# The last output block added to the residual from PSUM, and one weight transfer cut into nine unequal ones

### Which function is being tuned?

```python
x = x + o @ w_out[l]
h = rms_norm(x, norm2_g[l])
g, u = jnp.split(h @ w_up[l], 2, axis=-1)      # w_up: 2048 x 11264
g = causal_dwconv(g, conv_w[l], conv_b[l])
x = x + (jax.nn.gelu(g, approximate=False) * u) @ w_down[l]    # w_down: 5632 x 2048, float32
```

### What was edited?

`dfold` and its ScalarE copy are dropped for the last block. In their place VectorE has a step `dlast`: it adds partitions 0 to 63 of the PSUM bank to the residual in two pieces of 256 columns, and then partitions 64 to 127. The last tile reports each of its two matmuls by itself. Besides, the pair that starts 24 tiles from the end (`APART`, the twelfth pair from the end and the last of the third block) is loaded by nine transfers of 1, 2, 4, 6, 8, 10, 12, 14 and 71 rows instead of one of 128; the first eight report to semaphores of their own, and TensorE waits for all nine before the pair.

```diff
--- before.py
+++ after.py
@@ -121,6 +121,12 @@
 TILES = DOWN_AT + COLS * DOWN_PAIRS
 
 
+APART = TILES - 24
+APART_ROWS = []
+for rows in (1, 2, 4, 6, 8, 10, 12, 14, 71):
+    APART_ROWS.append((sum(n for _, n in APART_ROWS), rows))
+
+
 OUT_PARTS = [(c, slice(c * BLK, (c + 1) * BLK)) for c in range(COLS - 1)]
 OUT_PARTS += [(COLS - 1, slice(n, n + BLK // 2)) for n in (D - BLK, D - BLK // 2)]
 
@@ -245,9 +251,8 @@
         put(at + 3, ("uturn", s))
         put(at + 4, ("gelu", s))
         put(at + 4.5, ("gate", s))
-    for n, (c, _) in enumerate(OUT_PARTS):
-        at = DOWN_AT + DOWN_PAIRS * (c + 1)
-        put(at + 1.5 if c < COLS - 1 else at - 0.25, ("dfold", n))
+    for c in range(COLS - 1):
+        put(DOWN_AT + DOWN_PAIRS * (c + 1) + 1.5, ("dfold", c))
 
     def prepared(i):
 
@@ -281,7 +286,7 @@
                 elif UP_AT <= i < DOWN_AT and (i - UP_AT) % (2 * PAIRS) == 2 * PAIRS - 1:
                     steps.append(("gevac", (i - UP_AT) // 16))
                 elif i >= DOWN_AT and (i - DOWN_AT) % DOWN_PAIRS == DOWN_PAIRS - 1:
-                    steps.append(("devac", (i - DOWN_AT) // DOWN_PAIRS))
+                    steps.append(("devac", (i - DOWN_AT) // DOWN_PAIRS) if i < TILES - 1 else ("dlast",))
             steps += beside[4 * i + q]
     return steps
 
@@ -695,6 +700,10 @@
                 src = w_up[(i - UP_AT) // 2]
             else:
                 src = w_down[(i - DOWN_AT) // 2]
+            if i == APART:
+                for n, (row, rows) in enumerate(APART_ROWS):
+                    sp.dma_start(w_two[slot_of[i]][row:row + rows], src[row:row + rows]).then_inc(x_in[n] if n < PAIRS else raw_in[landing_of[i]], 16)
+                return
             if landing_of[i] == landing_of[i + 1]:
                 sp.dma_start(w_two[slot_of[i]][:], src).then_inc(raw_in[landing_of[i]], 16)
                 return
@@ -1080,10 +1089,7 @@
                 act.wait_ge(pair_done, DOWN_AT + DOWN_PAIRS * (c + 1))
                 if c >= 2:
                     act.wait_ge(out_ready, c - 1)
-                for part_c, cols in OUT_PARTS:
-                    if part_c == c:
-                        cols = slice(cols.start % BLK, (cols.stop - 1) % BLK + 1)
-                        copy(d_nat[:, c % 2, cols], bank[(c + 1) % 2][:, cols], d_evac)
+                copy(d_nat[:, c % 2, :], bank[(c + 1) % 2][:], d_evac)
 
     @block.vector
     def _(dve):
@@ -1366,6 +1372,19 @@
                 dve.wait_ge(shared_full, shared_value)
                 cols = resid[0:OWN, OUT_PARTS[step[1]][1]]
                 v.tensor_tensor(cols, bank[shared][0:OWN, 0:cols.shape[1]], cols, ALU.add).then_inc(out_ready, 1)
+            elif kind == "dlast":
+
+                acc = bank[COLS % 2]
+                for half in range(2):
+                    dve.wait_ge(pair_done, TILES + half)
+                    for _, cols in OUT_PARTS[COLS - 1:]:
+                        sums = acc[OWN * half:OWN * (half + 1), cols.start % BLK:(cols.stop - 1) % BLK + 1]
+                        ins = v.tensor_tensor(resid[0:OWN, cols], sums, resid[0:OWN, cols], ALU.add)
+                        if half:
+                            ins.then_inc(out_ready, 1)
+                        else:
+                            linked(ins)
+                    settle()
 
     @block.tensor
     def _(pe):
@@ -1388,13 +1407,17 @@
                 pe.wait_ge(last_half_in, 16)
             elif part == 0:
                 pe.wait_ge(raw_in[landing_of[i]], 16 * use_of[i])
+                if i == APART:
+                    for n in range(PAIRS):
+                        pe.wait_ge(x_in[n], 32)
 
         def two_halves(i, b, lhs, first, last):
 
             for k in range(2):
                 loaded(i, k)
                 ins = nc.tensor.matmul(bank[b][OWN * k:OWN * (k + 1), :], lhs(k), tile_of(i)[:, k, :], start=first, stop=last)
-            ins.then_inc(pair_done, 1)
+                if k or i == TILES - 1:
+                    ins.then_inc(pair_done, 1)
 
         def own_rows(i, b, first, last, own_of):
```

### Where does the old version spend its time?

How to read it: one execution, slowest core, us unless ns; L and a number is a source line. 1 busy time by engine, 2 the same in 40 slices (tenths; PEclk the granted TensorE clock), 3 DMA queues, 4 the chain that set the end, 5 groups by cost and what they waited for, 6 DMA issues and landing times.

```text
span 666.7 us, 7187 instructions; the slowest of 8 cores (661.4 to 666.7 us)
## 1 busy us (share of the span) xinstructions
PE 622.8 (93%) x2820; PEld 287.8 (43%) x2820; DVE 192.3 (29%) x416; ACT 166.2 (25%) x337; POOL 54.4 (8%) x86
## 2 busy tenths in 40 slices
PE   5999999999987999999999999999999999985666
PEld 4777678772227893223333332333333333321111
DVE  3765779736658420023101110111011001000000
ACT  5866632522336530011211110111011101000000
POOL 2000001163632000100000000000000000000000
PEclk9999999999999999999999999999999999999999
DMA  7999926599999299999999999999999999999993
GB/s 223 295 313 336 335 74 212 174 315 309 325 329 299 110 304 347 322 334 323 338 343 343 335 335 337 333 345 326 342 336 342 336 339 339 347 326 341 339 336 125
DMA packets 40619, 202.69 MB, mean 304 GB/s; under 512 B 4816, under 2 KB 11744, under 8 KB 21578
## 3 DMA queue, kind: packets, MB, share of 16 engines
q1 hardware_dynamic: 39882, 200.66, 89.8%
q0 software_dynamic: 704, 1.58, 1.3%
HBM read 201.65 MB, written 0.57 MB: 303 GB/s over the span
## 4 chain that ended last, share of the span: by engine, by line
PE 73%; DMA 16%; DVE 3%; ACT 3%; SPq 2%; issue 2%; ACTq 0%; DVEq 0%
PE bank L1529 23%; PE bank L1396 14%; DMA w_two<-in_w_down 14%; PE bank L1403 8%; PE bank L1381 5%; PE bank L1382 5%; PE bank L1383 5%; PE bank L1412 4%; DMA x_raw<-in_xT 2%; PE bank L1695 2%; SPq L683 2%; PE bank L1552 1%; PE bank L1647 1%; PE bank L1437 1%; ACT w_hi L866 1%
## 5 line engine op out<-in xcount | busy, mean ns | idle before, releaser
L1529 PE MATMUL bank<-w_two,x2T 128*66 128x512 f32 x280 | 122.9, 594 | 0.0
L1396 PE MATMUL bank<-w_two,gated 128*64 128x512 f32 x296 | 69.0, 600 | 21.0 <-DMA w_two<-in_w_down 21.0
L1352 DVE SCALAR_TENSOR_TENSOR conv<-bank,conv_par,conv 128x64 f32<-128x64 f32 x88 | 18.9, 278 | 217.2 <-ACT conv L1065 216.8
L1396 PE MATMUL bank<-w_two,x2T 128*64 128x512 f32 x336 | 79.3, 601 | 0.0
L1381 PE MATMUL bank<-w_hi,acts_hi 128*128 128x512 f32 (+2 forms) x192 | 73.1, 381 | 0.9 <-DVE w_lo L1118 0.5
L1529 PEld LDWEIGHTS bank<-w_two,x2T 128*66 128x66 f32 x280 | 37.9, 138 | 82.8 <-issue 82.8
L1382 PE MATMUL bank<-w_lo,acts_hi 128*128 128x512 f32 (+2 forms) x192 | 71.6, 373 | 0.0
L1383 PE MATMUL bank<-w_hi,acts_lo 128*128 128x512 f32 (+2 forms) x192 | 71.1, 371 | 0.0
L1118 DVE TENSOR_TENSOR w_lo<-w_raw,w_hi 128x1024 fp32r<-128x1024 f32 (+1 forms) x40 | 45.3, 1146 | 16.5 <-ACT w_hi L866 16.3
L1396 PEld LDWEIGHTS bank<-w_two,gated 128*64 128x64 f32 x296 | 19.3, 136 | 69.2 <-DMA w_two<-in_w_down 35.3
L866 ACT ACTIVATE w_hi<-w_raw 128x1024 fp32r<-128x1024 f32 (+1 forms) x40 | 38.8, 990 | 28.5 <-PE bank L1383 26.3
(11 more groups left out here) (224 smaller groups left out, 625.1 us busy)
## 6 DMA issues: line engine op xcount, KB each, us to landing
w_two<-in_w_up SPq DMA_DIRECT2D x77, 1024.0 KB, 25.1
w_two<-in_w_down SPq DMA_DIRECT2D x37, 1024.0 KB, 30.5
w_raw<-in_w_in SPq DMA_DIRECT2D x32, 512.0 KB, 17.9
w_two<-in_w_out SPq DMA_DIRECT2D x15, 1024.0 KB, 18.3
w_two<-in_w_q SPq DMA_DIRECT2D x11, 1024.0 KB, 10.9
w_raw<-in_w_up SPq DMA_DIRECT2D x22, 512.0 KB, 23.1
w_two<-in_x_and_v SPq DMA_DIRECT2D x8, 1024.0 KB, 14.3
w_raw<-in_w_down SPq DMA_DIRECT2D x13, 512.0 KB, 31.9
```

The source lines that it names most:

```text
L1352: ins = v.scalar_tensor_tensor(conv[:, j, :], window, cp[:, tap:tap + 1], conv[:, j, :], ALU.mult, ALU.add)
L1396: ins = nc.tensor.matmul(bank[b][OWN * k:OWN * (k + 1), :], lhs(k), tile_of(i)[:, k, :], start=first, stop=last)
L1529: ins = nc.tensor.matmul(bank[b][0:ROWS, :], x2T[:, 2 * j + part, :], tile_of(i)[:, part, :], start=j == 0 and part == 0, stop=j == PAIRS ...
```

### How long did it take before?

| | |
|---|---|
| time, median of 3 | 675.17 us |
| span of the profiled execution, slowest core (core 2) | 666.7 us |
| spans of the 8 cores | 661.4 to 666.7 us |
| TensorE busy | 622.8 us, 93% |
| VectorE / ScalarE / GpSimd busy | 192.3 / 166.2 / 54.4 us |
| share of 16 DMA engines taken by the sync engine's queue | 89.8% |
| moved over the span | 202.69 MB, mean 304 GB/s |
| mean granted TensorE clock, share of full speed | 0.997 |

### What was expected?

The prediction took the last block as bound by its weights, the end set by the last DMA engine to finish. It summed 675.2 + 23.5 (rows) - 8.5 (hidden) + 1.0 (clock) - 1.0 (shorter end) = 690 us, range 683 to 700.

### What happened to the run time?

Slower: a run takes 3.0% more time than it did.

With the change the kernel takes 697.04 us (median of 4 runs, 693.81 to 718.32) against 675.86 us before on the same chip: ratio 1.0299, 95% interval 1.0276 to 1.0321.

The account below looks back on a forecast made before the run.

Parts of the forecast that it names:

- the price of the rows: In the cut pair: 71 rows, 582 KB, go through one DMA engine, which finishes about 23.5 us later.
- the clock: Before the last matmuls: TensorE idles and may start the rest at a lower clock, perhaps 1 us.
- what is hidden: At the end of the loads: engines do not end together, so 8.5 us of the loaded engine's delay is absorbed.
- a transfer uses as many engines as divide its rows: In the nine transfers: only engines dividing the rows evenly are used, so 71 rows, a prime, use one engine.
- an average engine: At the end of the loads: a loaded engine finishing some 6 us before the last would hide 6 us.
- The shorter end: End of the last block: dropping copy and folding matmul saves about 1.2 us, counted as 1.0 with four VectorE additions.

### Why the time rose, and what of the prediction held

The main cause is the transfer of 71 rows. It ran on one DMA engine of 16, and the end of the kernel waited for that engine: over the last ten microseconds of loads the DMA share was 0.07 at 28 GB/s. The rest of the 16 engines had nothing left to move, and the loaded one had gone on while they were dry. With the 71 rows cut in 64 and 7, and all else of the change kept, the loss fell from 20.3 to 4.2 us, so 16.1 us belong to it. With 40 and 31 rows, which leaves 31 on one engine, it was 11.1 us. The 690 us predicted had this cause right and are 6 to 7 us short; its errors partly offset each other: the price of the rows and the clock were put too high, but so was what is hidden, and the cost of the cut itself was left out.

- That a transfer uses as many engines as divide its rows held. The counts of small packets rose by 42 in the changed kernel and by 64, 52, 112 and 18 with 64 and 7 rows, 40 and 31, eight times 16, and 64, 25 and 39, which is what one packet per engine and transfer gives by this rule. The Trainium skill, "DMA: Bandwidth & Descriptors", section "Why a DMA increments its semaphore by 16 and not by 1", states it, and these traces agree. It also says that the lowest-numbered engines are used; the traces don't number the engines, so that the short pieces and the 71 rows met on the same one is not shown, and the rows per engine below suppose it.
- The price of the 71 rows was put at 23.5 us, from 24 to 26 GB/s for one engine. Where one engine worked alone a packet of 8 KB took 309 ns, which is 26.5 GB/s, so 71 rows are 21.9 us. This term was 1.6 us too large.
- The step that failed is the hiding. The prediction let 8.5 us be absorbed because the engines end up to ten microseconds apart, and took the loaded one for an early one. Taking 66 rows off it, 20.4 us at 309 ns, won back 16.1 us, so 4.3 us were hidden, less than the 6 us that the prediction gave to an average engine. The last 36 of them, 11.1 us, won back 9.2 us, and the 30 before, 9.3 us, won back 6.9 us. Whether the loaded engine was a late one, or its other rows went faster while the rest were dry, was not separated.
- A term was missing: the cut by itself makes the stream slower. Eight equal transfers of 16 rows, with no engine loaded more than another, cost 2.3 us. For about 20 us the median packet of 8 KB took 411 to 515 ns in place of 309, and 0.8 MB less were moved, 2.4 us of the full rate. With 64 and 7 rows it was 1.2 MB, 3.6 us, so that most of the 4.2 us left there seems to be this; how much the 5 rows more on the first engine cost was not measured by itself.
- The lower clock was given 1 us, and it cost nothing where the pair stands. TensorE idled 31.1 us, the granted clock was 0.50, and the next 16 matmul instructions took 5.13 us where such a group takes 3.70 us at full clock. But after them TensorE had to wait for the loaded engine again. With the cut pair next to the last, the slow matmuls were the last ones, 6.52 us in place of 3.70, and there the clock did cost 2.8 us.
- The shorter end was to give 1.0 us: 1.2 us of copy and folding matmul dropped, less 0.2 us for two more additions of about 0.42 us each. That holds only if these two run beside the last matmuls, and the trace shows all four after them. Alone the new end measured a ratio of 0.9997 (0.9984 to 1.001), nothing that can be told from zero, and the trace shows 0.5 us: 1.55 us from the last matmul to the last addition, against 2.09 us.
- A held issue looked like a cause and did not set the end. Behind the 71 rows the sync engine spent 22.9 us in one issue, and the rate fell to 79 GB/s. But on all 8 cores some packet was under way at every moment from 600 us to the end of the last load, so the loaded engine went on while the others were dry. And with the cut pair next to the last, the last matmuls waited for that pair itself and for no load issued after it, and the kernel was still 20.2 us slower (a single execution, so without an interval).

The sum of the terms as measured: 20.4 - 4.3 = 16.1 us for the 66 rows, and 4.2 us for the rest, in which the shorter end is already counted; the terms of the prediction came to 15.0 us. The sum supposes that the rest costs the same with 71 rows as with 64 and 7. The differences between medians are uncertain by about 1.5 us each, as the intervals of the ratios show.

### What carries over to other kernels?

Count the rows of a transfer before cutting it: 71, a prime, puts 568 KB on one engine, and this kernel then ended with that engine, 0.23 to 0.26 us later for each such row of 8 KB. Don't credit a heavy piece with the slack of the earliest engine: of 20.4 us of rows only 4.3 us were hidden here. And in a stretch that the DMA bounds, even a cut into equal pieces of 16 rows cost 2.3 us, so a pair was better left whole here, as nothing waited for a part of it.

### What did the runs show of the hardware that was not expected?

A single pair cut in pieces slows the whole stream for longer than it takes to move. At about 340 GB/s a pair of 1 MB is 3.1 us of traffic, but for about 20 us the median packet of 8 KB took up to 572 ns (three transfers) in place of 309 ns, at a DMA share of 1.00; afterwards, around 635 us, the rate was 368 and 403 GB/s for a while with eight and three pieces, above the usual 340. The slow packets appear in the five kernels with a pair cut at this place, and not in the one with the new end and whole pairs. Why the packets become slower is open.

One transfer with a long share on one engine can hold the sync engine in a later issue, and through it the loads of all other engines: for 22.9 us with 71 rows on one engine and for 12.1 us with 31, where the longest issue of a weight pair in the kernel before took 8.0 us.
